# ScalarE's queue instead of SyncE's for the w2 tiles of three expert groups

**Trace summary.** The page is one execution under the profiler, slowest core; times in us unless marked ns, Lnnn a source line. Parts: engine busy times, 40 slices in busy tenths (PEclk is TensorE's granted clock), DMA queues, the critical chain, the costliest instruction groups (busy, mean ns, idle before and its releaser), DMA issues.

```text
span 1573.2 us, 17878 instructions
## 1 busy us (share of the span) xinstructions
PE 1322.9 (84%) x7334; PEld 675.1 (43%) x7334; DVE 622.1 (40%) x1218; ACT 302.0 (19%) x748; POOL 21.6 (1%) x36
## 2 busy tenths in 40 slices
PE   8999999999667668678799999999987667767666
PEld 7987544464212133233279765445632211312211
DVE  5776676354122121121165866763531121121122
ACT  2235421241000001000032453221400000000002
POOL 2000000000000000000000000000000000000000
PEclk9999999999888888888899999999998887897888
DMA  9742136979999999999986323478799999999996
GB/s 301 232 165 81 58 130 213 355 252 398 428 428 428 427 427 427 427 428 427 421 279 192 123 81 108 163 260 289 280 426 429 427 429 427 426 428 427 429 427 267
DMA packets 99047, 502.29 MB, mean 319 GB/s; under 512 B 6545, under 2 KB 43473, under 8 KB 71185
## 3 DMA queue, kind: packets, MB, share of 16 engines
q1 hardware_dynamic: 96240, 496.49, 79.3%
q10 hardware_dynamic: 1888, 4.19, 0.7%
q0 software_dynamic: 832, 0.38, 0.3%
HBM read 500.00 MB, written 1.05 MB: 318 GB/s over the span
## 4 chain that ended last, share of the span: by engine, by line
PE 59%; DMA 34%; DVE 2%; ACT 2%; issue 2%; SPq 1%; DVEq 0%; ACTq 0%
DMA ring<-in_w_dram 19%; DMA shared<-in_w_dram 11%; PE banks L2533 9%; PE banks L2824 8%; PE banks L2438 6%; PE banks L2588 5%; PE banks L2907 5%; DMA pair_low<-in_w_dram 4%; PE banks L3019 3%; PE banks L2330 3%; PE banks L2431 3%; PE banks L2844 2%; PE banks L2699 1%; PE banks L2925 1%; PE banks L2732 1%
## 5 line engine op out<-in xcount | busy, mean ns | idle before, releaser
L2824 PE MATMUL banks<-ring,v 128*32 128x512 f32 x1280 | 281.8, 719 | 102.0 <-DMA ring<-in_w_dram 96.2
L2824 PEld LDWEIGHTS banks<-ring,v 128*32 128x32 f32 x1280 | 64.4, 128 | 264.3 <-DMA ring<-in_w_dram 137.5
L2907 PE MATMUL banks<-ring,pair_low 128*32 128x512 f32 x512 | 117.0, 728 | 33.6 <-DMA ring<-in_w_dram 26.7
L2824 PE MATMUL banks<-shared,v 128*32 128x512 f32 x224 | 123.5, 712 | 22.6 <-DMA shared<-in_w_dram 22.6
L2824 PE MATMUL banks<-pair_low,v 128*32 128x512 f32 x192 | 105.2, 704 | 16.7 <-DMA pair_low<-in_w_dram 16.7
L1926 DVE COPY q<-banks 128x512 f32<-128x512 f32 x16 | 11.1, 692 | 225.8 <-PE banks L2907 186.0
L1922 DVE TENSOR_TENSOR q<-banks,q 128x512 f32<-128x512 f32 x16 | 11.1, 692 | 214.4 <-PE banks L2824 210.9
L2907 PE MATMUL banks<-pair_low 128*32 128x512 f32 x128 | 70.1, 702 | 8.9 <-DMA pair_low<-in_w_dram 7.5
L1915 DVE TENSOR_SCALAR q<-q 128x512 f32<-128x512 f32 x16 | 6.8, 427 | 158.3 <-ACT q L1159 158.3
L2773 PE MATMUL banks<-v,h 128*128 128x128 f32 x448 | 59.1, 295 | 11.6 <-issue 11.6
L2907 PE MATMUL banks<-shared,pair_low 128*32 128x512 f32 x96 | 53.5, 718 | 15.8 <-DMA shared<-in_w_dram 15.8
(11 more groups left out here) (419 smaller groups left out, 2213.1 us busy)
## 6 DMA issues: line engine op xcount, KB each, us to landing
ring<-in_w_dram SPq DMA_DIRECT2D x112, 2048.0 KB, 22.2
ring<-in_w_in_dram SPq DMA_DIRECT2D x52, 1024.0 KB, 7.8
pair_low<-in_w_dram SPq DMA_DIRECT2D x20, 2048.0 KB, 24.7
shared<-in_w_dram SPq DMA_DIRECT2D x20, 2048.0 KB, 28.7
ring<-in_w_dram SPq DMA_DIRECT2D x36, 1024.0 KB, 14.4
kk<-in_w_dram SPq DMA_DIRECT2D x8, 2048.0 KB, 22.8
ring<-in_w_branch_dram SPq DMA_DIRECT2D x12, 1024.0 KB, 6.4
ring<-in_w_out_dram SPq DMA_DIRECT2D x8, 1024.0 KB, 13.8
```

The costliest lines, as they stand in the source:

```text
L2824: last = nc.tensor.matmul(bank[2 + m][e * CAP:(e + 1) * CAP, :], xt[:, k, e * CAP:(e + 1) * CAP], ws[e][:, k * 512:(k + 1) * 512], start=k ...
L2907: last = nc.tensor.matmul(bank[6 + half][e * CAP:(e + 1) * CAP, :], hiddenT[:, k, e * CAP:(e + 1) * CAP], ws[e][:, k * D + half * 512:k * ...
```

**Starting point.**

- median of 3 runs: 1572.6 us (1572.48 to 1576.56)
- the profiled execution: 1575.33 us, its span 1573.2 us
- granted TensorE clock, mean: 0.918
- PE busy: 1322.9 us (84%)
- ACT busy: 302.0 us (19%)
- queue q1 (SyncE's): 496.49 MB, 79.3% of 16 engines
- queue q10: 4.19 MB, 0.7% of 16 engines
- chain that ended last: PE 59%, DMA 34%

**Task.**

```python
def expert_block(args):
    xb, e = args
    return (jax.nn.silu(xb @ w1[e]) * (xb @ w3[e])) @ w2[e]

yr = lax.map(expert_block, (xr, blk_e)).reshape(rows, d)
y = jax.ops.segment_sum(yr * row_w[:, None], row_tok, num_segments=t)
```

**Modification.** For groups 4 to 6 of each layer SyncE issues only the w1 and w3 tiles. ScalarE issues the four w2 tiles right after it has started the exponential of the same group, with the same wait for the places. The order of the places, the tiles and their semaphores are as before.

```diff
+ACT_LOADS = range(CHECK, QUADS - 1)
...
                     if q < QUADS - 1:
-                        pair_turns(q, range(3))
+                        pair_turns(q, range(2 if q in ACT_LOADS else 3))
...
-            def experts_round(S, wait_w1, rd, look, fresh, spread=False):
+            def load_w2(l, q):
+
+                for j in range(2 * KD, 2 * KD + QUAD):
+                    n = pair_no(q, j)
+                    wait_place_free(act, l, n)
+                    act.dma_start(pair_flat(n).rearrange("p (a n) -> p a n", a=1), pair_source(l, q, j)).then_inc(pair_sem(n), 16)
+
+            def experts_round(S, wait_w1, rd, look, fresh, spread=False, after_exp=None):
...
                 nc.scalar.activation(act_e, bank[2][:, :], ACT.Exp, scale=-1.0).then_inc(S["e_made"], 1)
+                if after_exp is not None:
+                    after_exp()
...
                     experts_round(S, lambda e: e.wait_ge(slot_free, done_at(l, q, KD - 1)),
-                                  l * QUADS + q, looks_ahead(q), q == CHECK, l == DEPTH - 1 and q == QUADS - 1)
+                                  l * QUADS + q, looks_ahead(q), q == CHECK, l == DEPTH - 1 and q == QUADS - 1,
+                                  (lambda: load_w2(l, q)) if q in ACT_LOADS else None)
```

**Outcome.** The edit hardly moved the run time (+0.35%).

| | before | after |
|---|---|---|
| median of ten runs each | 1575.11 us | 1578.51 us |
| range | 1571.14 to 1576.56 | 1577.27 to 1581.55 |
| ratio, 95% interval | | 1.0035 (1.0026 to 1.0043) |
| span of the profiled execution | 1573.2 us | 1576.6 us |
| q1 (SyncE's queue), q10 (ScalarE's) | 496.49 MB, 4.19 MB | 446.16 MB, 54.53 MB |

By the ratio the kernel is slower by 0.35%, which is 5.5 us (4.1 to 6.8) of 1575. The medians of the table differ by only 3.4 us. Three of the ten runs of the kernel before are those taken ahead of the change, and its runs scatter between about 1571 and 1577 us. In 33 later runs its median was 1572.83 us, 5.7 us under 1578.51.

What follows compares the result with a forecast made beforehand. It took DMA, at about 428 GB/s, as the bound: a 0.3 us gap in each of six groups gives 2 us, and extras for slower w3 and mixed queues make it 3.5 us, so 1576 us, range 1571 to 1585.

Steps and rivals of the forecast that it cites:

- DMA is the limit, so only a DMA gap costs: In the changed groups DMA moves 425 to 432 GB/s without a gap; only a DMA gap costs time.
- The two queues share evenly: Assumed for w2 on the second queue: sharing begins at +2.9 us, and w3's remaining 8.0 us take 16.
- w3 8 us late, at +18.9 us after w1; its matmuls done at +28.5: In each changed group w3 lands at +18.9 us instead of +10.9 after w1; TensorE ends w3 at +28.5.
- The gap is 0.3 us a group, six of them 2 us, with extras 3.5 us: Queues dry at +30.5 us, next w1 moving from +30.8: 0.3 us a group, 2 us for six, 3.5 with extras.
- The sum: Per changed group: 10.9 us of w3 plus 19.6 of w2 after w1, so the queues run dry at +30.5 us.
- Extra for w3 at a low clock: Slower w3 matmuls after a longer idle; with mixed queues, this raises the six groups' 2 us to 3.5 us.
- The rival of 2.5 us in each of six groups: Slower w3 matmuls or over half the rate for the second queue: 15 us, 1588 us; slower in general had 0.34.
- No gain to be had, and ScalarE's own issues harmless: At most 1% of DMA time to win, faster 0.06; ScalarE's issues delay only copies that wait for TensorE anyway.
- The likeliest case: Whole kernel about the same time, chance 0.6, with 1576 us predicted.

**Why the prediction was right in its mechanism and short in its size.**

The main cause: with w2 on a second queue, w3, which is needed first, gets only half of the DMA rate and lands 10 us later after the end of w1 (21.1 us instead of 10.9, group 5 of layer 1). Its places come free that much later, and w1 of the next group, which must wait for them, is issued when both queues have all but run empty. In each layer this opens one large gap, 2.9 us in layer 0 and 3.1 us in layer 1, and in the other groups gaps of 0 to 1.2 us; in sum 6.4 us more transfer is missing than before, and the kernel is 5.5 us slower by the ratio of the runs. When half of w3's matmuls were left out, so that the places came free about 4 us sooner, w3 landed as late but no gap opened, and the change cost nothing (0.4 us less than the same kernel without it).

- **DMA is the limit, so only a DMA gap costs.** Held. Across six kernels the missing transfer goes with the time: 1.8 us before, 8.3 us with the change (5.5 us slower), 4.7 us with only group 5's w2 on ScalarE's queue (2.4 us slower), 2.4 us with one w2 tile of each four there (0.9), 4.0 us with w2 issued after w3's third tile (1.3), 1.6 us with w2 on SyncE's queue behind the exponential (0.3). The last three losses are within noise of none. The forecast read 425 to 432 GB/s before; one slice of its rows has 421, which changes nothing.
- **The two queues share evenly.** Held, though it was an assumption: w3 tiles came 4.9 us apart before, 8.6 and 9.8 after. The Trainium skill (DMA: Bandwidth & Descriptors, section on queues, rings and completion order) says that each DMA engine goes round-robin between the queues it has work for; the trace, with w3's tiles at about half their rate, agrees.
- **w3 8 us late, at +18.9 us after w1; its matmuls done at +28.5.** The direction held; measured in group 5 of layer 1 were +21.1 and +30.4. w1 of that group had itself become faster (7.06 us instead of 8.76): its granted clock was 1.00 throughout, where before it was 0.64 and 0.51 in the first 4 us. TensorE had waited 1.60 us just before it instead of 3.85. So more of w3 was left to share. The forecast took all six groups as alike, and they were not: from the end of w1 to the end of w3's matmuls they took 26.9, 27.1 and 30.4 us in layer 0, 20.9, 30.4 and 24.9 in layer 1.
- **The gap is 0.3 us a group, six of them 2 us, with extras 3.5 us.** This is the term that was mis-sized. The sum had the queues run dry when the last tile would land, 30.5 us after w1, as if nothing behind a tile moved before that tile had landed. In the changed kernel, from 1402.79 us, when w1's last tile had landed, to 1440.3 us, when the next w1 was issued, SyncE's queue moved 7.13 MB of w3's 8.39, and ScalarE's all but 0.03 MB of w2. So some 1.26 MB of w3, 2.9 us at 427.5 GB/s, had moved before, and the queues held that much less than the sum took. The rate sinks from 1436 us on, four microseconds before w1 is issued at 1440.30, and is back only at 1444. With only group 5's w2 moved it fell at 1434 to 1436 us, when by the sum some 5 us of transfer should have been left.
- **Two errors against each other.** With 2.9 us less in the queues the sum's own steps would give a gap of about 3.2 us in each group, 19 us in all (my estimate). Only two of the six groups had such a gap. That the forecast of 3.5 us is near the measured loss is in part luck; so is its nearness to the 3.4 us between the medians. Of the 3.5 us only 2 were worked out.
- **Extra for w3 at a low clock.** Not found: after the longer wait (granted clock 0.50 from 1416 us on, the lower level of 1.2 GHz) w3 took 9.28 us, against 9.59 before. The rival of 2.5 us in each of six groups did not come about, though its size was passed in one group of each layer, by a later w3 and emptier queues, not by slower matmuls.
- **No gain to be had, and ScalarE's own issues harmless.** Held: with the same 24 tiles on ScalarE's queue but issued after w3's third tile, the kernel was within 1.3 us (-0.2 to 2.7) of before.
- **The likeliest case.** It was about the same time, by 1576 us from a base of 1572.6, 0.2% slower. It came about, with a loss of 0.35%, larger by the mis-sized gap.

What stays open: whether the last microsecond with w2 issued after w3's third tile is real, and why w3 came so much later after w1 in group 6 of layer 0 and group 5 of layer 1 than in the others. That a gap needs the faster w1 was tried and is not so: with only group 5's w2 moved w1 took 9.50 us, w3's matmuls ended 26.9 us after it, and about 2 us were lost there in layer 1.

**What to carry to other kernels.**

When transfers bound a kernel and each is issued as a place comes free, one queue gives the order of need for nothing; a second queue shares the rate evenly, so a transfer that is needed later delays one that is needed now, and all that waits for its place. If a second queue must be used, issue on it only when little of what is needed first is still outstanding: with one tile left, rather than two or three, the loss fell from 5.5 to 1.3 us. And do not estimate from the landing of the last tile when a queue runs dry: here it held 2.9 us less than the landings said, so some microseconds of slack are needed.

**What the runs showed of the hardware that was not expected.**

- Running dry and refilling are slopes. The rate fell over about 4 us and came back over about 4 us, and 3.1 us of transfer were lost where the sum of the forecast had 0.3. When a tile had landed, 1.26 MB of the tiles behind it on the same queue had already been moved (group 5, layer 1).
- Issue instructions were longer in such places: SyncE's first two after the dry queue took 1.41 us together, where 0.33 and 0.43 us had been usual, and with only group 5's w2 moved one took 1.44 us. But this is no sign of a dry queue: in the kernel before, one issue took 1.47 us at 643.08 us, with the DMA at 410 GB/s. Four issues of ScalarE took 1.78 us in the changed kernel and 3.56 us when they came after w3's third tile.
- Both queues together moved no more than one, 426 to 430 GB/s in the full slices with either kernel. The Trainium skill (DMA: Bandwidth & Descriptors, section with rules for kernel authors) says that spreading transfers over the issuing engines does not help bandwidth; the trace agrees.
